# Output projection and FFN of a layer as one stage, by thirds of the tokens

## The edit

`add_out_phase` and `ffn_phase` become one `tail_phase`. The projection runs by thirds of the tokens (384 each), all eight output tiles for one third, then for the next. The cut weights of all eight tiles stay in SBUF (`WB`, 64 KB per partition); tile 0's remainder is made by VectorE, the others by GpSimd. The cut of a third of `HT`, the residual add, squares, sum of squares, factor, scale and cut of the norm are all done by thirds: third b-1 is normed while TensorE makes third b. A third's sums are two matmuls put between tiles. The first two FFN tiles also go by thirds, in the order (0,0), (0,1), (1,0), (1,1), (0,2), (1,2) of tile and third. `WB`'s space is used again for the FFN's weights and products; `HT` and `HL` get places of their own. The rest of the FFN is as before.

```diff
-def add_out_phase(nc, K, w, gate):
...
-def ffn_phase(nc, A, K, layer, gain, shift, gate):
-    XT, X, PT = K["XT"], (K["HU"], K["HL"]), K["PT"]
+def third_of(b):
+    return slice(b * THIRD, b * THIRD + THIRD)
+def parts_of(b):
+    return ((0, CTX, 0), (CTX, THIRD, 1)) if b == 0 else ((b * THIRD, b * THIRD + THIRD, 1),)
+def scaled_before(b, k):
+    return (2 * k if b == 0 else 2 * KD + (b - 1) * KD + k)
+def matmul_third(pe, out, W, X, kt, b, ready=None):
+    for k in range(kt):
+        if ready is not None:
+            ready(k)
+        mm = matmul_split(pe, [out], lambda a: W[a][:, k, :], lambda a: [X[a][:, k, third_of(b)]], k == 0, k == kt - 1)
+    return mm
...
+def tail_phase(nc, A, K, layer, w_mix, gate_mix, gain, shift, gate):
+    XT, PT, rstd, HT, HL = K["XT"], K["PT"], K["rstd"], K["HT"], K["HL"]
...
+        HU = sbuf(ctx, nc, "HU", [P, KD, T])
+        X = (HU, HL)
+        WB = sbuf(ctx, nc, "split_w", [P, KD, 2, KD, P])
         W = sbuf(ctx, nc, "ffn_w", [P, 2, KD, P])
-        WU, WL = [sbuf(ctx, nc, n, [P, 2, KD, P]) for n in ("ffn_w_upper", "ffn_w_lower")]
-        with ExitStack() as norm_ctx:
-            tmp = sbuf(norm_ctx, nc, "norm_tmp", [P, 4, T])
-        GU, GL = [sbuf(ctx, nc, n, [P, GS, T]) for n in ("g_upper", "g_lower")]
+        WU, WL = WB[:, 0:2, 0], WB[:, 0:2, 1]
+        rest_w = WB[:, 2:KD].rearrange("p m a k c -> p (m a k c)")
+        GU, GL = [rest_w[:, i * GS * T:(i + 1) * GS * T].rearrange("p (g t) -> p g t", t=T) for i in range(2)]
         u = sbuf(ctx, nc, "u_tile", [P, T])
-        acc = K["rstd"]
+        tmp = sbuf(ctx, nc, "norm_tmp", [P, 2, THIRD])
+        acc = rstd
         tp = sbuf(ctx, nc, "ffn_taps", [P, 10])
         gt = sbuf(ctx, nc, "tile_gate", [P, 2, 2])
         ps = psum(ctx, nc, "ffn_ps", [P, 2, 3, 512])
...
+                    for m in range(KD):
+                        if m == 2:
+                            sp.wait_ge(s["o_lower0"], 1)
+                        elif m > 2:
+                            sp.wait_ge(s["o_lower"], m - 2)
+                        sp.dma_start(W[:, m % 2], mix_src[m]).then_inc(o_in[m % 2], 16)
+                    sp.wait_ge(s["o_lower"], KD - 1)
...
-                    for h in range(2):
-                        pe.wait_ge(low[h], 1)
-                    for h, mm in first_tiles(pe, ps, (WU, WL), X, norm):
-                        mm.then_inc(mm_done[h], 1)
+                    def mix(n):
+                        b, m = divmod(n, KD)
+                        if m == 0:
+                            pe.wait_ge(s["o_lower0"], 1)
+                        elif b == 0:
+                            pe.wait_ge(s["o_lower"], m)
+                        if n >= 2:
+                            pe.wait_ge(s["o_added"], n - 1)
+                        matmul_third(pe, po[:, n % 2, 0:THIRD], (WB[:, m, 0], WB[:, m, 1]), X, KD, b,
+                                     (lambda k: pe.wait_ge(s["h_lower"], KD * b + k + 1)) if m == 0 else None).then_inc(s["o_mm"], 1)
+                    def sum_third(b):
+                        if b:
+                            pe.wait_ge(s["o_log"], b)
+                        pe.wait_ge(s["o_sum"], (KD - 2) * (b + 1))
+                        pe.wait_ge(s["o_squared"], KD * (b + 1))
+                        pe.matmul(ps[:, 1, 2, 0:THIRD], K["ones"][:], rstd[:, third_of(b)], start=True, stop=False)
+                        pe.matmul(ps[:, 1, 2, 0:THIRD], K["ones"][:], u[:, third_of(2)], start=False, stop=True).then_inc(s["o_summed"], 1)
+                    def first(h, b):
+                        if b == 0:
+                            pe.wait_ge(low[h], 1)
+                        if (h, b) == (1, 2):
+                            pe.wait_ge(s["o_log"], 3)
+                        if h == 0:
+                            ready = lambda k: pe.wait_ge(s["n_lower"], scaled_before(b, k + 1) if b == 2 else scaled_before(b + 1, 0))
+                        else:
+                            ready = None
+                        mm = matmul_third(pe, ps[:, h, b, 0:THIRD], (WU[:, h], WL[:, h]), X, KD, b, ready)
+                        if b == 2:
+                            mm.then_inc(mm_done[h], 1)
+                    for n in range(3 * KD):
+                        mix(n)
+                        if n in (KD, 2 * KD):
+                            sum_third(n // KD - 1)
+                    first(0, 0)
+                    sum_third(2)
+                    for h, b in ((0, 1), (1, 0), (1, 1), (0, 2), (1, 2)):
+                        first(h, b)
...
+                    def square_third(b, m):
+                        n = KD * b + m
+                        act.wait_ge(s["o_added"], n + 1)
+                        if m == KD - 1:
+                            if b:
+                                act.wait_ge(s["o_summed"], b)
+                        elif m > 2:
+                            act.wait_ge(s["o_sum"], (KD - 2) * b + m - 2)
+                        elif b:
+                            act.wait_ge(s["o_sum"], (KD - 2) * b)
+                        dst = rstd[:, third_of(b)] if m == 0 else u[:, third_of(2 if m == KD - 1 else m % 2)]
+                        act.activation(dst, XT[:, m, third_of(b)], ACT.Square).then_inc(s["o_squared"], 1)
+                    def factor(b):
+                        act.wait_ge(s["o_summed"], b + 1)
+                        act.activation(rstd[:, third_of(b)], ps[:, 1, 2, 0:THIRD], ACT.Ln, bias=K["eps"][:],
+                                       scale=1.0 / D).then_inc(s["o_log"], 1)
+                        act.wait_ge(s["o_log"], b + 1)
+                        act.activation(rstd[:, third_of(b)], rstd[:, third_of(b)], ACT.Exp, scale=-0.5).then_inc(s["o_inv"], 1)
+                    def norm_upper(b, k):
+                        for i, (x, y, cond) in enumerate(parts_of(b)):
+                            act.wait_ge(s["scaled"], scaled_before(b, k) + i + 1)
+                            act.activation(HU[:, k, x:y].bitcast(F32R), tmp[:, k % 2, x - b * THIRD:y - b * THIRD], ACT.Identity,
+                                           bias=shift[:, k, cond:cond + 1]).then_inc(s["n_upper"], 1)
+                    for b in range(3):
+                        for m in range(KD):
+                            square_third(b, m)
+                            if b and m == 1:
+                                factor(b - 1)
+                            if b and m > 1:
+                                norm_upper(b - 1, m - 2)
+                        if b:
+                            norm_upper(b - 1, KD - 2)
+                            norm_upper(b - 1, KD - 1)
+                    factor(2)
+                    for k in range(KD):
+                        norm_upper(2, k)
+                    act.wait_ge(s["n_lower"], scaled_before(3, 0))
...
-                    norm.vector(dve, [lambda: cut_both(0), lambda: cut_both(1)])
+                    def h_cut(b, k, low_k):
+                        if k is not None:
+                            x = third_of(b)
+                            upper(dve, HU[:, k, x], HT[:, k, x]).then_inc(s["h_upper"], 1)
+                        if low_k is not None:
+                            x = third_of(b)
+                            dve.wait_ge(s["h_upper"], KD * b + low_k + 1)
+                            lower(dve, HL[:, low_k, x], HT[:, low_k, x], HU[:, low_k, x]).then_inc(s["h_lower"], 1)
+                    def mix_cut(m):
+                        dve.wait_ge(o_in[m % 2], 16 * (m // 2) + 16)
+                        upper(dve, WB[:, m, 0], W[:, m % 2]).then_inc(s["o_upper"], 1)
+                    def add_third(b, m):
+                        n = KD * b + m
+                        dve.wait_ge(s["o_mm"], n + 1)
+                        for x, y, cond in parts_of(b):
+                            o = XT[:, m, x:y]
+                            ins = dve.scalar_tensor_tensor(out=o, in0=po[:, n % 2, x - b * THIRD:y - b * THIRD],
+                                                           scalar=gate_mix[:, m, cond:cond + 1], in1=o, op0=ALU.mult, op1=ALU.add)
+                        ins.then_inc(s["o_added"], 1)
+                    def square_sum(b, m):
+                        dve.wait_ge(s["o_squared"], KD * b + m + 1)
+                        if m > 1:
+                            dve.wait_ge(s["o_sum"], (KD - 2) * b + m - 1)
+                        x = third_of(b)
+                        dve.tensor_tensor(rstd[:, x], rstd[:, x], u[:, third_of(m % 2)], ALU.add).then_inc(s["o_sum"], 1)
+                    def scale(b, k):
+                        dve.wait_ge(s["o_inv"], b + 1)
+                        if k >= 2:
+                            dve.wait_ge(s["n_lower"], scaled_before(b, k - 1))
+                        elif b:
+                            dve.wait_ge(s["n_lower"], scaled_before(b, 0) - (1 - k) * len(parts_of(b - 1)))
+                        for x, y, cond in parts_of(b):
```

(91 more changed lines are left out.)

## The computation

```python
for layer in range(DEPTH):
    ...
    y = jnp.concatenate([ya, yb], axis=-1) @ P['ab_w_out'][j]
    ...
    y = yc @ P['ml_w_out'][j]
    ...
    x = x + g1 * y
    h = rms_norm(x, P['norm2_g'][layer]) * (1.0 + sc2) + sh2
    x = x + g2 * conv_ffn(h, P['ffn_w_in'][layer], P['ffn_conv_w'][layer], P['ffn_conv_b'][layer],
                          P['ffn_w_out'][layer], on_grid)
```

## Baseline

| | |
|---|---|
| median of three runs | 4504.29 us |
| the profiled execution's own time | 4509.82 us |
| its span in the trace | 4508.2 us |
| TensorE matmul busy | 3921.2 us (87%) |
| VectorE busy | 2178.5 us (48%) |
| ScalarE busy | 1014.5 us (23%) |
| GpSimd busy | 886.7 us (20%) |
| mean granted TensorE clock | 0.933 |
| layer 0: first matmul of the projection | 1917.6 us |
| layer 0: first matmul of the FFN | 2047.5 us |

### Its profile

How to read it: one execution, slowest core, us unless ns; L and a number is a source line. 1 busy time by engine, 2 the same in 40 slices (tenths; PEclk the granted TensorE clock), 3 DMA queues, 4 the chain that set the end, 5 groups by cost and what they waited for, 6 DMA issues and landing times. The chain is left out here.

```text
span 4508.2 us, 85476 instructions
## 1 busy us (share of the span) xinstructions
PE 3921.2 (87%) x34561; PEld 3565.6 (79%) x34561; DVE 2178.5 (48%) x3722; ACT 1014.5 (23%) x1709; POOL 886.7 (20%) x710
## 2 busy tenths in 40 slices
PE   5999888377777788598999999799986889999998
PEld 3999533266666677398999999799875889999998
DVE  2433345343333355546564565622076566546555
ACT  3100233422222343503110010211154031001001
POOL 2222000000000342021212222122123212222221
PEclk8999889698889799799999999999998899999999
DMA  4222477411211222401111111122232111111111
GB/s 139 80 90 90 149 258 244 175 45 45 59 45 45 75 83 58 155 28 47 38 45 44 37 40 44 30 91 80 83 101 94 38 38 37 47 42 36 46 47 63
DMA packets 418935, 341.30 MB, mean 76 GB/s; under 512 B 62452, under 2 KB 398509, under 8 KB 416109
## 3 DMA queue, kind: packets, MB, share of 16 engines
q1 hardware_dynamic: 407137, 268.05, 19.7%
q0 software_dynamic: 10384, 60.98, 3.4%
q10 hardware_dynamic: 1152, 8.39, 0.5%
HBM read 260.87 MB, written 76.33 MB: 75 GB/s over the span
## 5 line engine op out<-in xcount | busy, mean ns | idle before, releaser
L91 POOL TENSOR_TENSOR ffn_w_lower<-ffn_w,ffn_w_upper 128x1024 fp32r<-128x1024 f32 x164 | 393.3, 2398 | 1358.3 <-DVE ffn_w_upper L86 1358.3
L923 DVE SCALAR_TENSOR_TENSOR rstd<-u_tile,ffn_taps,rstd 128x945 f32<-128x945 f32 (+3 forms) x440 | 490.4, 1114 | 85.3 <-ACT rstd L870 71.3
L99 PE MATMUL ffn_ps<-HU,ffn_w_upper 128*128 128x384 f32 x2112 | 481.9, 335 | 28.7 <-DVE ffn_w_lower L91 25.7
L99 PE MATMUL ffn_ps<-HL,ffn_w_upper 128*128 128x384 f32 x2112 | 481.2, 335 | 0.0
L99 PE MATMUL ffn_ps<-HU,ffn_w_lower 128*128 128x384 f32 x2112 | 480.4, 335 | 0.0
L99 PEld LDWEIGHTS ffn_ps<-HU,ffn_w_upper 128*128 128x128 f32 x2112 | 377.1, 188 | 31.5 <-issue 28.8
L99 PEld LDWEIGHTS ffn_ps<-HL,ffn_w_upper 128*128 128x128 f32 x2112 | 378.0, 189 | 0.0
L99 PEld LDWEIGHTS ffn_ps<-HU,ffn_w_lower 128*128 128x128 f32 x2112 | 377.6, 188 | 0.0
L99 PE MATMUL ffn_out_ps<-g_upper,ffn_w_upper 128*128 128x384 f32 x1056 | 355.6, 337 | 22.9 <-DVE g_lower L91 14.4
L99 PE MATMUL ffn_out_ps<-g_lower,ffn_w_upper 128*128 128x384 f32 x1056 | 354.5, 336 | 0.0
L99 PE MATMUL ffn_out_ps<-g_upper,ffn_w_lower 128*128 128x384 f32 x1056 | 354.3, 336 | 0.0
(11 more groups left out here) (467 smaller groups left out, 6319.1 us busy)
## 6 DMA issues: line engine op xcount, KB each, us to landing
ffn_w<-in_ffn_w_in_dram SPq DMA_DIRECT2D x88, 512.0 KB
ada_w<-in_ada_w_dram SPq DMA_DIRECT2D x40, 1024.0 KB, 5.5
rwkv_units<-unit_rows POOLq DMA_DIRECT2D x8, 2304.0 KB, 9.1
un<-rwkv_units SPq DMA_DIRECT2D x36, 512.0 KB, 3.4
z_even<-z_tile POOLq DMA_DIRECT2D x31, 576.0 KB, 3.1
in_w<-in_ab_w_in_dram SPq DMA_DIRECT2D x31, 512.0 KB
gun<-gdn_units SPq DMA_DIRECT2D x72, 192.0 KB, 3.5
z_odd<-z_tile POOLq DMA_DIRECT2D x24, 576.0 KB, 4.9
```

The source lines that it names most:

```text
L91: return eng.tensor_tensor(out.bitcast(F32R), x, up, ALU.subtract)
L99: mm = pe.matmul(o, w(a).bitcast(F32R), r.bitcast(F32R), start=(first and n == 0), stop=(last and n == 2))
L923: dve.scalar_tensor_tensor(out=o, in0=i, scalar=tp[:, t:t + 1], in1=o, op0=ALU.mult, op1=ALU.add).then_inc(s["conv"] if n < NCONV else s[" ...
```

## Measured

The kernel now needs 1.1% less time.

The kernel after took 4458.85 us (median of four runs, 4452.94 to 4460.39), the kernel before, timed beside it, 4506.43 us (4496.99 to 4518.28): a ratio of 0.9891, with a 95% interval of 0.9865 to 0.9916. The gain is 47.6 us by the medians; the profiled executions have spans of 4508.2 and 4457.3 us, 50.9 us apart. The mean granted clock rose from 0.933 to 0.940.

A forecast was written before the change was run, and what follows sets the result against it. TensorE was taken to bound the kernel. Per layer 22 - 5 + 2.5 + 1 + 8 - 7 gave near 22 us, 44 in all, so 4504 - 44 = 4460 us, range 4442 to 4482.

The forecast's parts named there:

- The hole: Between projection and FFN: TensorE's pause of about 22 us shrinks to about 4 us of sums and 1 us of waiting.
- The slow start of the FFN: First FFN matmuls after the pause: their slow running, about 2.5 us for each layer, goes away.
- the start: Beginning of the projection: it comes about 1 us earlier in each layer.
- a loss of 7 us in the first third: Projection's first third: VectorE steps of 5.2 us against 4.16, half hidden, with the slow clock cost about 7 us.
- the 8 us that the old projection lost: Old projection: some 8 us beyond 99.8 us, from half-speed matmuls and waiting for the split of h.
- The other side: Projection: VectorE's short operations and ScalarE handshakes stretch 48 tile-thirds to 5.5 us, 64 us lost, 4525 us; slower 0.03.

## Looking back

### Why the prediction was right

**The main cause: the norm between projection and FFN no longer stops TensorE.** Before, TensorE did no projection or FFN matmul for 21.8 us in layer 0, while the squares were summed, the factor was made, a barrier was passed, the FFN's weights and the first norm tile were cut. After, the first FFN matmul starts 0.18 us after the last projection matmul, and what is left is three pairs of sums at 1.30 us and short waits (0.25, 1.22 us). Three runs, beside which the kernel before took 4512.9 us, show the cause. With the projection by thirds alone, the FFN behind a barrier as before, the kernel took 4484.8 us: of the 28 us gained in each layer about 12 stayed. In the joined stage, with the norm of the first two thirds moved behind the projection, it took 4491.9 us, and TensorE waited 12.95 us for it; with that norm in place but the first FFN tile waiting for all three thirds it took 4495.4 us, with a wait of 17.2 us (about 9, by an estimate, if the FFN had followed the norm tile by tile). So the whole gain needs both covers, thirds 0 and 1 behind the projection and third 2 behind the FFN's first tiles, and a joined stage without the first of them gives no more than two stages do.

**The hole.** The prediction said that the 22 us pause would shrink to about 4 us of sums and 1 us of waiting, 17 gained. In layer 0 two pairs of sums (2.6 us), the third pair with the wait behind it (2.7) and one wait of 0.25 us are left, 5.5 us of 21.8: 16 gained. Right in mechanism and size.

**The slow start of the FFN.** Before, the FFN's first matmuls ran at half the rate, and the prediction put the loss at 2.5 us. The granted clock was 0.78 over the 32 us round the pause and is 1.00 now. From the first FFN matmul to VectorE's first product of the FFN's two halves 40.0 us passed; 39.2 us now, though 2.7 us of sums and wait lie in it. So 3.5 us, an estimate from these marks, which also holds the other order of the first tiles.

**The step that was mis-sized: the start.** The prediction gave the start 1 us and set a loss of 7 us in the first third, from VectorE waiting for GpSimd, against the 8 us that the old projection lost; of VectorE's overrun it let the double PSUM buffer and the slow first tile hide half. Measured: the first matmul follows the first cut of h after 7.9 us, not 10.1, so 2.2 us; and the projection lost 2.5 us over its full rate, not 7 (2.0 of it in the slow first tile, 1916.16 to 1922.30). VectorE's step in the first third was 4.67 us and not 5.2. GpSimd's subtraction took 2.45 us there; the 3.50 us that the prediction went by came from one that began while VectorE was still busy with a subtraction, until 1922.54, in the timeline before:

```profile
1918.86 3.68 DVE L91 TENSOR_TENSOR h_lower<-HT,h_upper 128x1152 fp32r<-128x1152 f32 x1
```

The Trainium skill ("SBUF — State Buffer", section "Who interferes with whom") says that VectorE and GpSimd lock a shared port for a whole instruction, and that a VectorE instruction with two SBUF inputs contends with a GpSimd instruction that reads SBUF. The trace agrees: VectorE's subtraction of 384 columns took 0.55 us alone, 2.75 us beside GpSimd's. Little of that became TensorE's wait, because almost all of the overrun was hidden and not half. VectorE's first residual add ended at 1923.68, about 2.8 us before TensorE needed that PSUM buffer again (an estimate: the second tile began at 1922.30 and takes 4.16 us). By the sixth add VectorE had fallen back 3.1 us, and TensorE waited 0.25 us, once. With the thirds alone in two stages it waited 0.2 us there, so this part belongs to the thirds and not to the join.

**The sum.** The prediction took 22 us for each layer, 44 in all; the two stages gained 27.9 and 28.0, 55.9 in all. The time still came out near the forecast (4458.85 against 4460). The forecast started from 4504, and the kernel before ran at 4506.43 in the comparison, so 47.6 us were gained by the medians. In the profiled pair 5.0 of the 55.9 us came back outside these stages, which leaves 50.9; the profiled execution of the kernel before (4509.82 us) was also 3.4 us slower than its median. Of the 5.0 us, 3.8 lie between the first product of layer 0 and the first cut of layer 1. That stretch took 1421.9 us before, 1425.7 after, and 1422.8, 1423.6 and 1423.9 in the three other kernels by thirds. Within it the next layer's input stage, from its first store of `z_odd` to the last, took 303.8 us before and 305.0 to 306.7 in the four others. Its code is the same; the places of its tiles in memory are not. Executions also scatter ahead of the change (the first cut of layer 0 came between 1904.2 and 1911.0 us in the five traces), so with one trace of the kernel before it stays open how much of the 3.8 us belongs to the new places. Part of the near hit is thus luck: a gain taken too small by 6 us for each layer, and a return that was not foreseen.

**The other side.** The prediction's way to a slower kernel was that VectorE's short operations make all 48 tile-thirds (a third of an output tile each) last 5.5 us. In thirds 1 and 2 VectorE's adds of layer 0 followed TensorE at 4.16 us, after waits of up to 4.1 us for it; one add, at the change from third 1 to 2, came late and cost TensorE no wait. TensorE set the pace there.

### What to carry to other kernels

Where a reduction over all output tiles stands between two matmul stages, cut the work along the axis that the reduction does not run over: the reduction of one part can then run behind the matmuls of the next, and the first tiles of the following stage on the finished parts cover the last one. Check both covers, since joining the stages without the first of them gave nothing here (from the first cut of the projection's input to the FFN's first product 167.9 us in the joined stage, 167.2 in two). A vector engine whose step is longer than the matmul's for a few steps costs little as long as its total overrun is no larger than the lead that the output buffers give: here 3.1 us against a lead of about 2.8, and a wait of 0.25 us. A few more such steps would have been paid in full.

### What the runs showed of the hardware

- The clock fell after a pause that looks small. In the kernel before TensorE waited 3.2 us within the projection (for the cut of h, 1926.6 to 1929.8). Then it took 0.96 us for three matmuls (1930.87 to 1931.83) at a granted clock of 0.50, which is 1.2 GHz, in place of 0.52 at 1.00, until about 1933. After the 1.22 us wait of the new kernel it went on at 0.52. This second slow start is part of the 8 us that the old projection lost, and the thirds took it away. Before:

```profile
1929.82 1.26 PE L99 MATMUL out_ps<-h_upper,out_w_upper 128*128 128x384 f32 x3 [3.19 <-DVE h_lower L91]
1930.87 1.16 PE L99 MATMUL out_ps<-h_lower,out_w_upper 128*128 128x384 f32 x3
1931.83 1.16 PE L99 MATMUL out_ps<-h_upper,out_w_lower 128*128 128x384 f32 x3
```

- ScalarE loads a table twice for each factor, 1.28 us each time (one for the logarithm, one for the exponential), so thirds raise these loads from two to six for each layer. Only the last third's lie near the path: its first scaling came 3.75 us after ScalarE turned to the factor, and the FFN's tiles on thirds 0 and 1 cover that.
